# Attention with weights normalised ahead, values stationary in two column halves, and the output produced already turned

## The chip, the cores and the metric

The kernel runs on one core of a Trainium2 chip. The metric is device time in microseconds of one execution, the median of three runs: 2170.8 us (2170.42 to 2171.66).

## The reference

A decoder trunk of two layers on 256 tokens, width 2048, all in fp32. In each layer:

```
p   = RMSNorm(x) @ w_in                      # q | k | v | z | xBC | dt
A   = attention(q, k, v)                     # window 128, 16 heads of 64, 4 k/v heads
S   = Mamba-2 mixer(z, xBC, dt)              # conv, SiLU, chunked scan, gate, grouped RMSNorm
x   = x + concat([A, S]) @ w_out
x   = x + SwiGLU(RMSNorm(x))
```

The part that the change touches is the end of attention. With scores `s` (scaled, with distance penalty and mask) and a learned sink for each head:

```
m     = max(max_j s_j, sink)
p     = exp(s - m)
probs = p / (sum_j p_j + exp(sink - m))
out   = probs @ v
```

Queries come in two blocks of 128. Block 0 sees keys 0 to 127; block 1 sees keys 0 to 255. So one head has 3 tiles of 128x128 weights.

## The kernel before

All large products (w_in, w_out, gate, up, down) are split into a high and a low fp32r part, three products each. Weights stream from HBM in "pairs" (two tiles of 128 rows, 512 columns, 512 KB). For each pair SyncE loads it, ScalarE writes the high part (`split`, L839), VectorE the low part (`split_lo`, L1079), and TensorE runs 12 matmuls on it (`products`, L502). A ring of four buffers ties these together: ScalarE may split pair n when product n-4 is done.

Everything else is written out by hand into this stream: each engine has one loop over the pairs `p` of a layer, and a list of conditions on `p` says which small piece of work follows pair p on that engine. Each engine works strictly in that order, so the order of the calls in these loops is the schedule.

Attention runs at pairs 56 to 74, for eight pairs of heads a = 0 to 7, while the last projections of w_in (pairs to 71) and the first of w_out (pairs 72 on) are multiplied. Before the change, for head pair a:

- TensorE, behind pair 56+2a: `scores` (L628), both heads, each in its own half of the array's rows (64 rows), into PSUM banks 6 and 7.
- VectorE: `score` (L1208) adds the distance penalty, takes the maxima and forms the differences.
- ScalarE: `exps` (L936) exponentiates in place, four activations of 128 or 256 elements, and one for the sinks.
- TensorE, behind pair 58+2a: `turn_p` (L645), six 128x128 transposes of the weights into banks 4 and 5; ScalarE and VectorE copy one bank each to `pT` (`p_out`, L944 and L1225).
- TensorE, behind pair 59+2a: `weigh_v` (L655), six matmuls with the turned weights stationary and 65 columns moving: the 64 of the values and a column of ones, which gives the sum of the weights. Result in bank 6, queries on the partitions.
- VectorE: `normalise` (L1229) adds the sinks' terms, takes the reciprocal and scales 256 elements into `ao`.
- TensorE, behind pair 61+2a: `turn_ao` (L671), two transposes into bank 7, so that the output has its features on the partitions.
- ScalarE `ao_hi` (L948) and VectorE `ao_lo` (L1240) write the high and low part for w_out.

Pieces with other purposes lie in the same stretch: `turn_qk` 2 (eight transposes for query heads 8 to 15), ScalarE's evacuation of the gate columns (`evacuate`, L880, behind pairs 63 and 71), GpSimd's `gate` (L464), whose first product is over 128x1024 elements (L469), ScalarE's `gate_squares` (L952), and TensorE's `turn_g` (L677), the transposes of the gated mixer output.

Of the kernel before, what the change touches and what calls it, by code (L numbers as in the profile page):

```python
# [26 lines left out]
P = 128  # L27
N = 512
# [11 lines left out]
def hybrid_decoder(nc, x, attn_norm_w, w_in, q_norm_w, k_norm_w, sinks, conv_w, conv_b, dt_bias, a_log,  # L40
# [70 lines left out]
    with ctx:  # L111
# [74 lines left out]
        vaug = sb("vaug", [P, T, HKV, HEAD + 1])  # L186
        mx = sb("mx", [P, 4, 2, T])
        es = sb("es", [P, 2, 2, T])
        den = sb("den", [P, 2, 2, T])
# [36 lines left out]
        ao = under("ao", [P, 2, T, P])  # L226
# [38 lines left out]
        pT_act, pT_dve, pv_psum, ao_ready = sem("pT_act"), sem("pT_dve"), sem("pv_psum"), sem("ao_ready")  # L265
        aoT_psum, ma_hi, ma_lo = sem("aoT_psum"), sem("ma_hi"), sem("ma_lo")
# [85 lines left out]
        def _(pool):  # L352
# [36 lines left out]
            once(pool.memset(vaug[:, :, :, HEAD:HEAD + 1], 1.0))  # L389
# [105 lines left out]
        def _(pe):  # L495
# [119 lines left out]
            def turn_qk(layer, k):  # L615
                pe.wait_ge(qk_scaled, layer * 3 + (k + 1))
                if k == 2:
                    pe.wait_ge(pT_act, layer * 8 + 1)
                    pe.wait_ge(pT_dve, layer * 8 + 1)
# [6 lines left out]
                turned(4, tiles, qkT_psum)  # L626

            def scores(layer, a):  # L628
                pe.wait_ge(qkT_ready, layer * 3 + (2 if a < 4 else 3))
                if a == 0:  # L630
                    pe.wait_ge(y_ready, layer * 8 + 8)
                if a == 1:
                    pe.wait_ge(sc_ready, layer * 8 + 1)
                if a >= 2:
                    pe.wait_ge(ao_ready, layer * 8 + (a - 1))
                if a >= 3:
                    pe.wait_ge(ma_lo, layer * 8 + (a - 2))
                for half in range(2):
                    rows, j = slice(half * HEAD, (half + 1) * HEAD), 2 * a // Q_PER_KV
                    nc.tensor.matmul(ps[:, 6 + half, 0:P], qT[rows, a, 0:P], kT[rows, j, 0:P], start=True, stop=True)  # L640
                    last = nc.tensor.matmul(ps[:, 6 + half, P:3 * P], qT[rows, a, P:2 * P], kT[rows, j, :],  # L641
                                            start=True, stop=True)
                last.then_inc(sc_psum, 1)

            def turn_p(layer, a):  # L645
                pe.wait_ge(p_ready, layer * 8 + (a + 1))
                if a == 1:
                    pe.wait_ge(qkT_ready, layer * 3 + 3)
                if a:
                    pe.wait_ge(pT_act, layer * 8 + a)  # L650
                    pe.wait_ge(pT_dve, layer * 8 + a)
                turned(4, [(half * N + i * P, sc[:, a % 2, half, i * P:(i + 1) * P])
                           for half in range(2) for i in range(3)], pT_psum)

            def weigh_v(layer, a):  # L655
                pe.wait_ge(pT_act, layer * 8 + (a + 1))
                pe.wait_ge(pT_dve, layer * 8 + (a + 1))
                if a < 7:
                    pe.wait_ge(sc_ready, layer * 8 + (a + 2))
                else:  # L660
                    pe.wait_ge(ao_ready, layer * 8 + 7)
                w = HEAD + 1
# [8 lines left out]
            def turn_ao(layer, a):  # L671
                pe.wait_ge(ao_ready, layer * 8 + (a + 1))
                if a >= 6:
                    pe.wait_ge(ma_lo, layer * 8 + a)
                turned(7, [(t * P, ao[:, a % 2, t, :]) for t in range(T)], aoT_psum)
# [35 lines left out]
            for layer in range(DEPTH):  # L711
# [7 lines left out]
                for g in range(G_IN):  # L719
# [6 lines left out]
                    for q in range(PPG):  # L726
# [20 lines left out]
                        if p in (43, 51, 59):  # L747
# [3 lines left out]
                        if 59 <= p and p % 2:  # L751
                            weigh_v(layer, (p - 59) // 2)
                        if 61 <= p and p % 2:
                            turn_ao(layer, (p - 61) // 2)
                        if 56 <= p and p % 2 == 0:
                            scores(layer, (p - 56) // 2)
                        if 58 <= p and p % 2 == 0:
                            turn_p(layer, (p - 58) // 2)

                for n in range(DCH):  # L760
# [4 lines left out]
                    for q, r in enumerate(OUT_ROWS):  # L765
# [65 lines left out]
        def _(act):  # L831
# [48 lines left out]
            def evacuate(layer, g):  # L880
# [11 lines left out]
                for t in range(T):  # L892
                    last = nc.scalar.activation(stage[:, g % 2, t, 0:width], ps[:, in_bank(layer, g) + t, 0:width],
                                                ACT.Silu if g >= 7 else ACT.Copy, scale=rs[:, t:t + 1])
                    if g == 4:
                        last = nc.scalar.activation(vaug[:, t, :, 0:HEAD], ps[:, in_bank(layer, g) + t, width:N]
                                                    .rearrange("p (h d) -> p h d", d=HEAD), ACT.Copy, scale=rs[:, t:t + 1])
# [21 lines left out]
            def scale_qk(layer, k):  # L919
                act.wait_ge(qkT_psum, layer * 3 + (k + 1))  # L920
                for b in range(2):
                    dst = kT[:, 2 * b:2 * b + 2, :] if k == 0 else qT[:, 4 * (k - 1) + 2 * b:4 * (k - 1) + 2 * b + 2, :]
                    last = nc.scalar.activation(dst, ps[:, 4 + b, :].rearrange("p (a c) -> p a c", a=2), ACT.Copy,
# [24 lines left out]
            def ao_hi(layer, a):  # L948
                act.wait_ge(aoT_psum, layer * 8 + (a + 1))
                nc.scalar.copy(m_hi[:, a, :], ps[:, 7, 0:TOK]).then_inc(ma_hi, 1)  # L950
# [38 lines left out]
            for layer in range(DEPTH):  # L989
                base = layer * PAIRS  # L990
                for p in range(PAIRS):
# [29 lines left out]
                    if p in (43, 51, 59):  # L1021
# [10 lines left out]
                    if 58 <= p < 74 and p % 2 == 0:  # L1032
                        p_out(layer, (p - 58) // 2)
                    if 61 <= p < 75 and p % 2:
                        ao_hi(layer, (p - 61) // 2)
                    if p in (63, 71):
                        evacuate(layer, p // 8)
                    if p == 74:
                        ao_hi(layer, 7)
                    if p in (64, 72):  # L1040
                        gate_squares(layer, (p - 64) // 8)
                    if p in (73, 76):
                        g_hi(layer, (p - 73) // 3)
# [27 lines left out]
        def _(dve):  # L1071
# [157 lines left out]
            def normalise(layer, a):  # L1229
                dve.wait_ge(pv_psum, layer * 8 + (a + 1))  # L1230
                if a >= 2:
                    dve.wait_ge(aoT_psum, layer * 8 + (a - 1))
                pv = ps[:, 6, 0:2 * T * (HEAD + 1)].rearrange("p (h t e) -> p h t e", h=2, t=T)
                own.done(v_.tensor_tensor(den[:, 0, :, :], pv[:, :, :, HEAD], es[:, a % 2, :, :], ALU.add))
                own.done(v_.reciprocal(den[:, 1, :, :], den[:, 0, :, :]))
                v_.tensor_tensor(ao[:, a % 2, :, :].rearrange("p t (h d) -> p h t d", h=2), pv[:, :, :, 0:HEAD],
                                 den[:, 1, :, :].unsqueeze(3).broadcast_to([P, 2, T, HEAD]), ALU.mult) \
                    .then_inc(ao_ready, 1)

            def ao_lo(layer, a):  # L1240
                dve.wait_ge(ma_hi, layer * 8 + (a + 1))
                v_.tensor_tensor(m_lo[:, a, :], ps[:, 7, 0:TOK], m_hi[:, a, :].bitcast(F32), ALU.subtract) \
# [53 lines left out]
            for layer in range(DEPTH):  # L1296
                base = layer * PAIRS
                for p in range(PAIRS):
                    if 58 <= p < 72 and p % 2 == 0:
                        score(layer, (p - 56) // 2)  # L1300
                        p_out(layer, (p - 58) // 2)
# [25 lines left out]
                    if p == 72:  # L1327
                        p_out(layer, 7)
                    if 59 <= p < 75 and p % 2:
                        normalise(layer, (p - 59) // 2)  # L1330
                    if 61 <= p < 75 and p % 2:
                        ao_lo(layer, (p - 61) // 2)
                    if p == 74:
                        ao_lo(layer, 7)
                    if p in (73, 76):
                        g_lo(layer, (p - 73) // 3)
# [46 lines left out]
```

## Time and profile before

| | before |
|---|---|
| median of 3 runs | 2170.8 us |
| profiled execution: its time | 2170.57 us |
| profiled execution: its span | 2168.8 us |
| TensorE busy | 2156.2 us (99%) |
| TensorE weight loads | 1940.1 us (89%) |
| VectorE busy | 1198.4 us (55%) |
| ScalarE busy | 1001.6 us (46%) |
| GpSimd busy | 112.7 us (5%) |
| TensorE's granted clock, mean | 0.999 |
| the stretch with attention, layer 0 | 201.97 to 280.39 us: 78.42 us |
| the same, layer 1 | 1278.35 to 1356.79 us: 78.44 us |

In the profile PE is TensorE (matmuls), DVE VectorE, ACT ScalarE, POOL GpSimd. Matmuls overlap, so the distance between the starts of two rows of a timeline says what the first one costs, not its busy time. Two records stand for each fp32 matmul (two passes), one for a transpose and for each fp32r matmul.

### The profile page before, as it was taken

What the parts mean: (1) busy time and instruction counts of PE and PEld (TensorE: products, weight loads), DVE (VectorE), ACT (ScalarE), POOL (GpSimd) and SP (SyncE); (2) the same over time, 40 slices, a digit from 0 to 9 for tenths busy, and PEclk for the clock granted to TensorE, in tenths of its full rate; (3) what the DMA queues carried; (4) which work ended last, traced back from release to release, by engine and by line L of the source; (5) the groups of instructions that cost most, each with busy time, mean ns of one, the idle gap of its engine ahead of it and who ended that gap; (6) DMA issues with size and microseconds to landing.
All of it is one profiled execution on the core that took longest, in us unless ns stands there. A gap on an engine that the chain in (4) does not pass through costs nothing.

```text
span 2168.8 us, 33054 instructions
## 1 busy us (share of the span) xinstructions
PE 2156.2 (99%) x14202; PEld 1940.1 (89%) x14202; DVE 1198.4 (55%) x1360; ACT 1001.6 (46%) x1250; POOL 112.7 (5%) x157
## 2 busy tenths in 40 slices
PE   9999999999999999999999999999999999999999
PEld 7888888999999999888888887889999999988887
DVE  5866655555555555444467666555555555554443
ACT  5555655444444444434445556444444444443332
POOL 2023110000000000000000222000000000000000
PEclk9999999999999999999999999999999999999999
DMA  7554355666666666555556543566666666666663
GB/s 218 175 165 128 120 173 177 202 193 195 192 193 194 194 195 193 186 192 186 187 162 183 155 119 127 180 187 193 193 194 193 194 194 194 195 193 201 199 200 129
DMA packets 202882, 392.69 MB, mean 181 GB/s; under 512 B 12224, under 2 KB 12592, under 8 KB 202736
## 3 DMA queue, kind: packets, MB, share of 16 engines
q1 hardware_dynamic: 201952, 388.67, 58.6%
q0 software_dynamic: 784, 1.90, 0.4%
q8 instruction: 112, 1.84, 0.3%
q14 instruction: 34, 0.28, 0.0%
HBM read 388.43 MB, written 2.10 MB: 180 GB/s over the span
## 4 chain that ended last, share of the span: by engine, by line
PE 98%; ACT 1%; issue 0%; POOL 0%; SPq 0%; DMA 0%; DVE 0%; DVEq 0%; ACTq 0%
PE ps L502 48%; PE ps L690 44%; PE ps L511 2%; PE ps L604 1%; PE ps L553 0%; PE ps L668 0%; PE ps L667 0%; PE ps L640 0%; PE ps L641 0%; PE ps L666 0%; POOL ys L469 0%; DMA vrows<-in_k_norm_w_dram 0%; PE ps L609 0%; PE ps L612 0%; PE ps L595 0%
## 5 line engine op out<-in xcount | busy, mean ns | idle before, releaser
L1079 DVE TENSOR_TENSOR w_lo<-raw,w_hi 128x1024 fp32r<-128x1024 f32 x736 | 906.8, 1234 | 826.9 <-ACT w_hi L839 826.0
L839 ACT CAST w_hi<-raw 128x1024 fp32r<-128x1024 f32 x736 | 772.9, 1050 | 962.9 <-PE ps L690 526.2
L690 PE MATMUL ps<-h_hi,w_hi 128*128 128x256 f32 x2816 | 777.8, 276 | 0.0
L690 PE MATMUL ps<-h_hi,w_lo 128*128 128x256 f32 x2816 | 777.4, 276 | 0.0
L690 PE MATMUL ps<-h_lo,w_hi 128*128 128x256 f32 x2816 | 777.4, 276 | 0.0
L690 PEld LDWEIGHTS ps<-h_lo,w_hi 128*128 128x128 f32 x2816 | 528.5, 188 | 0.1
L690 PEld LDWEIGHTS ps<-h_hi,w_hi 128*128 128x128 f32 x2816 | 528.5, 188 | 0.1
L690 PEld LDWEIGHTS ps<-h_hi,w_lo 128*128 128x128 f32 x2816 | 528.6, 188 | 0.0
L502 PE MATMUL ps<-w_hi,f_hi 128*128 128x512 f32 x960 | 300.8, 394 | 0.0
L502 PE MATMUL ps<-w_hi,f_lo 128*128 128x512 f32 x960 | 299.4, 393 | 0.0
L502 PE MATMUL ps<-w_lo,f_hi 128*128 128x512 f32 x960 | 299.0, 392 | 0.0
L502 PEld LDWEIGHTS ps<-w_lo,f_hi 128*128 128x128 f32 x960 | 180.2, 188 | 41.2
L502 PEld LDWEIGHTS ps<-w_hi,f_lo 128*128 128x128 f32 x960 | 180.2, 188 | 40.9
L502 PEld LDWEIGHTS ps<-w_hi,f_hi 128*128 128x128 f32 x960 | 178.6, 188 | 38.9
L502 PE MATMUL ps<-w_hi,h_hi 128*128 128x512 f32 x576 | 188.1, 407 | 0.0
L502 PE MATMUL ps<-w_hi,h_lo 128*128 128x512 f32 x576 | 179.7, 393 | 0.0
L502 PE MATMUL ps<-w_lo,h_hi 128*128 128x512 f32 x576 | 179.6, 393 | 0.0
L502 PEld LDWEIGHTS ps<-w_lo,h_hi 128*128 128x128 f32 x576 | 108.4, 188 | 24.7
L502 PEld LDWEIGHTS ps<-w_hi,h_lo 128*128 128x128 f32 x576 | 108.2, 188 | 24.5
L502 PEld LDWEIGHTS ps<-w_hi,h_hi 128*128 128x128 f32 x576 | 103.3, 189 | 18.9 <-DVE w_lo L1079 0.7
L413 POOL TENSOR_TENSOR rsv<-xsum,numbers 128x2 f32<-128x2 f32 x4 | 1.0, 249 | 941.2 <-DVE xsum L1099 941.2
L1170 DVE SCALAR_TENSOR_TENSOR acc<-ps,vecs,acc 128x255 f32<-128x255 f32 (+2 forms) x96 | 46.2, 482 | 3.4
(193 smaller groups left out, 964.0 us busy)
## 6 DMA issues: line engine op xcount, KB each, us to landing
raw<-in_w_gate_dram SPq DMA_DIRECT2D x176, 512.0 KB, 3.6
raw<-in_w_up_dram SPq DMA_DIRECT2D x176, 512.0 KB, 3.6
raw<-in_w_down_dram SPq DMA_DIRECT2D x176, 512.0 KB, 4.6
raw<-in_w_in_dram SPq DMA_DIRECT2D x144, 512.0 KB, 3.6
raw<-in_w_out_dram SPq DMA_DIRECT2D x64, 512.0 KB, 4.6
out_dram<-xr SPq DMA_DIRECT2D x4, 512.0 KB, 6.1
xr<-in_x_dram POOLq DMA_DIRECT2D x3, 512.0 KB, 6.2
xr<-in_x_dram SPq DMA_DIRECT2D x1, 512.0 KB, 4.7
```

Of the source, the lines that this page charges most:

```text
L413: own.done(pool.tensor_tensor(v, total, const(MEANS.index(n)), ALU.mult))
L502: done = nc.tensor.matmul(ps[:, bank + t, :], lhs[:, rows + k, t * P:(t + 1) * P], w[:, slot, k, :], start=(first and k == 0 and w is w_hi ...
L511: done = nc.tensor.transpose(ps[0:src.shape[1], bank + at // N, at % N:at % N + src.shape[0]], src, ident[0:src.shape[0], 0:src.shape[0]])
L604: nc.tensor.matmul(ps[:, 7, 2 * P + k * HEAD:2 * P + (k + 1) * HEAD], decay[:, u % 2, k, :], xdt[:, u % 2, k * HEAD:(k + 1) * HEAD], start ...
L690: done = nc.tensor.matmul(ps[:, bank + m // 2, m % 2 * TOK:(m % 2 + 1) * TOK], w[:, slot, k, m * P:(m + 1) * P], h[:, rows + k, :], start= ...
L839: nc.scalar.copy(split_buffers(pair % PAIRS)[0][:, slot, :, :], raw[:, slot, :, :]).then_inc(hi_split, 1)
L1079: v_.tensor_tensor(lo[:, slot, :, :], raw[:, slot, :, :], hi[:, slot, :, :].bitcast(F32), ALU.subtract).then_inc(lo_split, 1)
L1170: ins = v_.scalar_tensor_tensor(acc[:, m, s:TOK], u[:, 0:TOK - s], tap(CONV_W - 1 - s), acc[:, m, s:TOK], ALU.mult, ALU.add)
```

## The change

- The sums of the weights come from the exponentials (`accum_out` into `p_total`); the column of ones is gone, and `vaug` becomes `vtok`.
- `normalise` runs before the weights are turned: it scales the weights themselves, in place, 768 elements for each head pair.
- `turn_p` moves from even to odd pairs (59+2a), `weigh_v` from odd to even (60+2a). Its operands change places: values stationary (64 columns), turned weights moving (256 and 128 columns); the two heads go to partitions 0 to 63 and 64 to 127 of bank 4.
- The result has its features on the partitions, so `turn_ao` and `ao` are gone; `ao_hi` and `ao_lo` read bank 4.
- Bank 4 is shared by turned weights and output, so `turn_p` of pair a waits for `ma_lo` of pair a-1, and `turn_g` 0 for that of pair 6. `turn_qk` 2 goes to banks 6 and 7.
- `turn_g` 0 moves from behind pair 73 to behind pair 72; `p_out` on VectorE to behind the split.

```
             def turn_p(layer, a):
-                pe.wait_ge(p_ready, layer * 8 + (a + 1))
-                if a == 1:
-                    pe.wait_ge(qkT_ready, layer * 3 + 3)
-                if a:
-                    pe.wait_ge(pT_act, layer * 8 + a)
-                    pe.wait_ge(pT_dve, layer * 8 + a)
+                pe.wait_ge(p_scaled, layer * 8 + (a + 1))
+                if a == 7:
+                    pe.wait_ge(mg_lo, layer * 4 + 2)
+                elif a:
+                    pe.wait_ge(ma_lo, layer * 8 + a)
                 turned(4, ...)

             def weigh_v(layer, a):
                 pe.wait_ge(pT_act, layer * 8 + (a + 1))
                 pe.wait_ge(pT_dve, layer * 8 + (a + 1))
                 j = 2 * a // Q_PER_KV
-                for half in range(2):
-                    o = [ps[:, 6, (half * T + t) * w:(half * T + t + 1) * w] for t in range(T)]
-                    nc.tensor.matmul(o[0], pT[:, half, 0:P], vaug[:, 0, j, :], start=True, stop=True)
-                    nc.tensor.matmul(o[1], pT[:, half, P:2 * P], vaug[:, 0, j, :], start=True, stop=False)
-                    last = nc.tensor.matmul(o[1], pT[:, half, 2 * P:3 * P], vaug[:, 1, j, :], start=False, stop=True)
+                for keys in range(T):
+                    for half in range(2):
+                        last = nc.tensor.matmul(ps[half * HEAD:(half + 1) * HEAD, 4, keys * P:TOK], vtok[:, keys, j, :],
+                                                pT[:, half, keys * TOK:TOK + keys * P], start=(keys == 0),
+                                                stop=(keys == T - 1))
                 last.then_inc(pv_psum, 1)

             def turn_g(layer, z):
                 pe.wait_ge(g_normed, layer * 4 + 2 * (z + 1))
-                if z:
-                    pe.wait_ge(mg_lo, layer * 4 + 2)
+                if z == 0:
+                    pe.wait_ge(ma_lo, layer * 8 + 7)
+                else:
+                    pe.wait_ge(ma_lo, layer * 8 + 8)

   ScalarE, exps:
-                        nc.scalar.activation(v, v, ACT.Exp, bias=mx[:, 2, half, t:t + 1])
+                        nc.scalar.activation(v, v, ACT.Exp, bias=mx[:, 2, half, t:t + 1],
+                                             accum_out=p_total[:, a % 2, half, t:t + 1])

   VectorE, normalise:
+                dve.wait_ge(p_ready, layer * 8 + (a + 1))
+                own.done(v_.tensor_tensor(den[:, 0, :, :], p_total[:, a % 2, :, :], es[:, a % 2, :, :], ALU.add))
                 own.done(v_.reciprocal(den[:, 1, :, :], den[:, 0, :, :]))
+                for t in range(T):
+                    v = sc[:, a % 2, :, t * P:(2 * t + 1) * P]
+                    last = v_.tensor_tensor(v, v, den[:, 1, :, t:t + 1].broadcast_to([P, 2, (t + 1) * P]), ALU.mult)
+                last.then_inc(p_scaled, 1)

   VectorE, the loop over pairs:
+                    if 58 <= p < 74 and p % 2 == 0:
+                        normalise(layer, (p - 58) // 2)
                     if 58 <= p < 72 and p % 2 == 0:
                         score(layer, (p - 56) // 2)
-                        p_out(layer, (p - 58) // 2)
                     if base + p + LEAD < ALL:
                         split_lo(base + p + LEAD)
...
                     if 59 <= p < 75 and p % 2:
-                        normalise(layer, (p - 59) // 2)
-                    if 61 <= p < 75 and p % 2:
-                        ao_lo(layer, (p - 61) // 2)
+                        p_out(layer, (p - 59) // 2)
+                    if 60 <= p < 76 and p % 2 == 0:
+                        ao_lo(layer, (p - 60) // 2)

   TensorE, behind pairs 72 to 76:
                         if p == 72:
+                            weigh_v(layer, 6)
+                            turn_g(layer, 0)
+                        if p == 73:
                             turn_p(layer, 7)
-                        if p == 73:
+                        if p == 74:
                             weigh_v(layer, 7)
-                            turn_ao(layer, 6)
-                            turn_g(layer, 0)
-                        if p == 74:
-                            turn_ao(layer, 7)
                         if p == 76:
                             turn_g(layer, 1)
```

ScalarE's loop follows: `p_out` behind the exponentials in odd pairs, `ao_hi` in even ones, the first `g_hi` at pair 72.

## Rows read from the trace of the kernel before

**Rows 1.** The page, busy time of each engine with its share and instructions.

```profile
PE 2156.2 (99%) x14202; PEld 1940.1 (89%) x14202; DVE 1198.4 (55%) x1360; ACT 1001.6 (46%) x1250; POOL 112.7 (5%) x157
```

**Rows 2.** Waits of TensorE: line, released by: us in total, times, longest.

```profile
PE ps L666 <- issue: 1.8, 2, 0.9
```

**Rows 3.** Timeline of TensorE, one frame: start, busy us, line, shape, count.

```profile
226.67 0.50 PE L640 MATMUL ps<-kT,qT 64*128 64x128 f32 x4
...
228.16 0.71 PE L502 MATMUL ps<-w_hi,h_hi 128*128 128x512 f32 x2
...
231.03 0.33 PE L666 MATMUL ps<-vaug,pT 128*128 128x65 f32 x2
...
232.46 0.71 PE L502 MATMUL ps<-w_hi,h_hi 128*128 128x512 f32 x2
...
235.39 0.50 PE L640 MATMUL ps<-kT,qT 64*128 64x128 f32 x4
```

**Rows 4.** Timeline of TensorE, the first head pairs of layer 0.

```profile
201.97 0.50 PE L640 MATMUL ps<-kT,qT 64*128 64x128 f32 x4
202.29 0.61 PE L641 MATMUL ps<-kT,qT 64*128 64x256 f32 x4
202.83 0.73 PE L502 MATMUL ps<-w_hi,h_hi 128*128 128x512 f32 x2
...
208.53 0.50 PE L640 MATMUL ps<-kT,qT 64*128 64x128 f32 x4
...
212.89 1.03 PE L511 MATMUL ps<-ident,stage 128*128 128x128 f32 x8
...
217.97 0.50 PE L640 MATMUL ps<-kT,qT 64*128 64x128 f32 x4
```

**Rows 5.** Timeline of TensorE, from scores 7 to the last output turning.

```profile
262.02 0.50 PE L640 MATMUL ps<-kT,qT 64*128 64x128 f32 x4
...
270.65 0.82 PE L511 MATMUL ps<-ident,sc 128*128 128x128 f32 x6
271.23 0.71 PE L502 MATMUL ps<-w_hi,f_hi 128*128 128x512 f32 x2
...
280.52 0.71 PE L502 MATMUL ps<-w_hi,f_hi 128*128 128x512 f32 x2
```

**Rows 6.** Timeline of TensorE, an undivided fp32 product of 256 columns.

```profile
143.69 0.65 PE L609 MATMUL ps<-xde,btok 128*128 128x256 f32 x2
```

**Rows 7.** Timeline of VectorE in the frame of rows 3.

```profile
227.66 1.02 DVE L1214 SCALAR_TENSOR_TENSOR sc<-dist,ps 128x384 f32<-128x384 f32 x2 [2.37 <-PE ps L641]
...
230.10 0.55 DVE L1227 COPY pT<-ps 128x384 f32<-128x384 f32 x1
230.57 2.35 DVE L1079 TENSOR_TENSOR w_lo<-raw,w_hi 128x1024 fp32r<-128x1024 f32 x2
232.84 0.15 DVE L1234 TENSOR_TENSOR den<-ps,es 128x4 f32<-128x4 f32 x1
```

**Rows 8.** Timelines of VectorE and TensorE, the stall at scores 5.

```profile
244.02 0.42 DVE L1242 TENSOR_TENSOR f_lo<-ps,f_hi 128x256 fp32r<-128x256 f32 x1 [1.19 <-ACT f_hi L950]
...
244.59 0.50 PE L640 MATMUL ps<-kT,qT 64*128 64x128 f32 x4 [0.41 <-DVE f_lo L1242]
```

**Rows 9.** Timeline of ScalarE: copy of turned weights, reading a running sum, evacuation.

```profile
228.44 0.48 ACT L946 COPY pT<-ps 128x384 f32<-128x384 f32 x1 [3.08 <-PE ps L511]
...
238.51 0.18 ACT L956 ACTIVATION_READ_ACCUMULATOR stage<-ys 128x1 f32 x1
...
268.48 1.28 ACT L893 ACT_TABLE_LOAD   x1
...
270.93 1.05 ACT L839 CAST w_hi<-raw 128x1024 fp32r<-128x1024 f32 x1
```

**Rows 10.** Timelines of GpSimd and VectorE behind the second gate evacuation.

```profile
271.12 2.40 POOL L469 TENSOR_TENSOR ys<-ys,stage 128x1024 f32<-128x1024 f32 x1 [26.06 <-ACT stage L893]
...
272.01 2.59 DVE L1079 TENSOR_TENSOR w_lo<-raw,w_hi 128x1024 fp32r<-128x1024 f32 x1 [2.67 <-ACT w_hi L839]
```

More of the change, by code:

```diff
@@ L184, in hybrid_decoder @@
         dte = sb("dte", [P, HS])
-        vaug = sb("vaug", [P, T, HKV, HEAD + 1])
+        vtok = sb("vtok", [P, T, HKV, HEAD])
         mx = sb("mx", [P, 4, 2, T])
         es = sb("es", [P, 2, 2, T])
+        p_total = sb("p_total", [P, 2, 2, T])
         den = sb("den", [P, 2, 2, T])
@@ L225, in hybrid_decoder @@
         dx = under("dx", [P, 2, GW])
-        ao = under("ao", [P, 2, T, P])
         xde = under("xde", [P, GW])
@@ L388, in _ @@
                 once(pool.memset(numbers[:, i:i + 1], value))
-            once(pool.memset(vaug[:, :, :, HEAD:HEAD + 1], 1.0))
             load_x(pool, 2)
@@ L617, in turn_qk @@
                 if k == 2:
-                    pe.wait_ge(pT_act, layer * 8 + 1)
-                    pe.wait_ge(pT_dve, layer * 8 + 1)
+                    pe.wait_ge(sc_ready, layer * 8 + 2)
                 elif k == 1:
@@ L625, in turn_qk @@
                     tiles = chunk_tiles(lambda t: stage[:, k % 2, t, :])
-                turned(4, tiles, qkT_psum)
+                turned(6 if k == 2 else 4, tiles, qkT_psum)
             def scores(layer, a):
-                pe.wait_ge(qkT_ready, layer * 3 + (2 if a < 4 else 3))
+                pe.wait_ge(qkT_ready, layer * 3 + (2 if a < 2 else 3))
                 if a == 0:
                     pe.wait_ge(y_ready, layer * 8 + 8)
-                if a == 1:
[L633 to L637, printed above, removed]
+                else:
+                    pe.wait_ge(sc_ready, layer * 8 + a)
                 for half in range(2):
@@ L657, in weigh_v @@
                 pe.wait_ge(pT_dve, layer * 8 + (a + 1))
[L658 to L662, printed above, removed]
-                j = 2 * a // Q_PER_KV
-                for half in range(2):
-                    o = [ps[:, 6, (half * T + t) * w:(half * T + t + 1) * w] for t in range(T)]
-                    nc.tensor.matmul(o[0], pT[:, half, 0:P], vaug[:, 0, j, :], start=True, stop=True)
-                    nc.tensor.matmul(o[1], pT[:, half, P:2 * P], vaug[:, 0, j, :], start=True, stop=False)
-                    last = nc.tensor.matmul(o[1], pT[:, half, 2 * P:3 * P], vaug[:, 1, j, :], start=False, stop=True)
-                last.then_inc(pv_psum, 1)
[L671 to L675, printed above, removed]
+                j = 2 * a // Q_PER_KV
+                for keys in range(T):
[3 more added lines that the diff above has]
+                                                stop=(keys == T - 1))
+                last.then_inc(pv_psum, 1)
             def turn_g(layer, z):
                 pe.wait_ge(g_normed, layer * 4 + 2 * (z + 1))
-                if z:
-                    pe.wait_ge(mg_lo, layer * 4 + 2)
+                if z == 0:
+                    pe.wait_ge(ma_lo, layer * 8 + 7)
+                else:
+                    pe.wait_ge(ma_lo, layer * 8 + 8)
                 turned(4, chunk_tiles(lambda t: ys[:, t, z * N:(z + 1) * N]), gT_psum, 2)
@@ L746, in _ @@
                             conv_out(layer, p // 8 - 1)
-                        if p in (43, 51, 59):
+                        if p in (43, 51):
                             turn_qk(layer, (p - 43) // 8)
@@ L750, in _ @@
                             (scan_a, scan_b)[p % 2](layer, (p - 40) // 2)
[L751 to L754, printed above, removed]
                         if 56 <= p and p % 2 == 0:
                             scores(layer, (p - 56) // 2)
-                        if 58 <= p and p % 2 == 0:
-                            turn_p(layer, (p - 58) // 2)
+                        if 59 <= p and p % 2:
+                            turn_p(layer, (p - 59) // 2)
+                        if 60 <= p and p % 2 == 0:
+                            weigh_v(layer, (p - 60) // 2)
+                        if p == 59:
+                            turn_qk(layer, 2)
                 for n in range(DCH):
@@ L895, in evacuate @@
                     if g == 4:
-                        last = nc.scalar.activation(vaug[:, t, :, 0:HEAD], ps[:, in_bank(layer, g) + t, width:N]
+                        last = nc.scalar.activation(vtok[:, t, :, :], ps[:, in_bank(layer, g) + t, width:N]
                                                     .rearrange("p (h d) -> p h d", d=HEAD), ACT.Copy, scale=rs[:, t:t + 1])
@@ L922, in scale_qk @@
                     dst = kT[:, 2 * b:2 * b + 2, :] if k == 0 else qT[:, 4 * (k - 1) + 2 * b:4 * (k - 1) + 2 * b + 2, :]
-                    last = nc.scalar.activation(dst, ps[:, 4 + b, :].rearrange("p (a c) -> p a c", a=2), ACT.Copy,
+                    last = nc.scalar.activation(dst, ps[:, (6 if k == 2 else 4) + b, :].rearrange("p (a c) -> p a c", a=2), ACT.Copy,
                                                 scale=vecs[:, V_K:V_K + 1] if k == 0 else qw[:, :])
@@ L948, in ao_hi @@
             def ao_hi(layer, a):
-                act.wait_ge(aoT_psum, layer * 8 + (a + 1))
-                nc.scalar.copy(m_hi[:, a, :], ps[:, 7, 0:TOK]).then_inc(ma_hi, 1)
+                act.wait_ge(pv_psum, layer * 8 + (a + 1))
+                nc.scalar.copy(m_hi[:, a, :], ps[:, 4, 0:TOK]).then_inc(ma_hi, 1)
             def gate_squares(layer, z):
@@ L1020, in _ @@
                         to_tokens(layer, p // 8 - 1)
-                    if p in (43, 51, 59):
+                    if p in (43, 51):
                         scale_qk(layer, (p - 43) // 8)
@@ L1031, in _ @@
                         exps(layer, (p - 57) // 2)
-                    if 58 <= p < 74 and p % 2 == 0:
-                        p_out(layer, (p - 58) // 2)
-                    if 61 <= p < 75 and p % 2:
-                        ao_hi(layer, (p - 61) // 2)
+                    if 59 <= p < 75 and p % 2:
+                        p_out(layer, (p - 59) // 2)
+                    if p == 59:
+                        scale_qk(layer, 2)
+                    if 60 <= p < 76 and p % 2 == 0:
+                        ao_hi(layer, (p - 60) // 2)
                     if p in (63, 71):
                         evacuate(layer, p // 8)
-                    if p == 74:
-                        ao_hi(layer, 7)
+                    if p in (72, 76):
+                        g_hi(layer, (p - 72) // 4)
                     if p in (64, 72):
                         gate_squares(layer, (p - 64) // 8)
-                    if p in (73, 76):
-                        g_hi(layer, (p - 73) // 3)
                     if p in (81, 89, 97, 105):
@@ L1229, in normalise @@
             def normalise(layer, a):
[L1230 to L1234, printed above, removed]
+                dve.wait_ge(p_ready, layer * 8 + (a + 1))
+                own.done(v_.tensor_tensor(den[:, 0, :, :], p_total[:, a % 2, :, :], es[:, a % 2, :, :], ALU.add))
                 own.done(v_.reciprocal(den[:, 1, :, :], den[:, 0, :, :]))
-                v_.tensor_tensor(ao[:, a % 2, :, :].rearrange("p t (h d) -> p h t d", h=2), pv[:, :, :, 0:HEAD],
-                                 den[:, 1, :, :].unsqueeze(3).broadcast_to([P, 2, T, HEAD]), ALU.mult) \
-                    .then_inc(ao_ready, 1)
+                for t in range(T):
+                    v = sc[:, a % 2, :, t * P:(2 * t + 1) * P]
+                    last = v_.tensor_tensor(v, v, den[:, 1, :, t:t + 1].broadcast_to([P, 2, (t + 1) * P]), ALU.mult)
+                last.then_inc(p_scaled, 1)
             def ao_lo(layer, a):
                 dve.wait_ge(ma_hi, layer * 8 + (a + 1))
-                v_.tensor_tensor(m_lo[:, a, :], ps[:, 7, 0:TOK], m_hi[:, a, :].bitcast(F32), ALU.subtract) \
+                v_.tensor_tensor(m_lo[:, a, :], ps[:, 4, 0:TOK], m_hi[:, a, :].bitcast(F32), ALU.subtract) \
                     .then_inc(ma_lo, 1)
@@ L1326, in _ @@
                         score(layer, 0)
-                    if p == 72:
-                        p_out(layer, 7)
                     if 59 <= p < 75 and p % 2:
-                        normalise(layer, (p - 59) // 2)
-                    if 61 <= p < 75 and p % 2:
-                        ao_lo(layer, (p - 61) // 2)
[L1333 to L1336, printed above, removed]
+                        p_out(layer, (p - 59) // 2)
+                    if 60 <= p < 76 and p % 2 == 0:
+                        ao_lo(layer, (p - 60) // 2)
+                    if p in (72, 76):
+                        g_lo(layer, (p - 72) // 4)
                     if P_OUT <= p < P_FF and p % 8 == 7:
```

6 lines of the change are left out of this document (2 added, 4 removed).

## The prediction

> **What bounds the kernel now.** I read the busy shares first: TensorE is busy for 2156.2 of 2168.8 us, 99% [rows 1], so only what lengthens or shortens TensorE's own stream can move the time. Then the waits of TensorE: in the attention part there are two kinds, one in each layer, 0.9 us ahead of the last head pair's value product [rows 2] and about half a microsecond once at a score block [rows 8]. So the changed part is to be read from the timeline of TensorE, and, since the change puts new waits into it, from those of VectorE, ScalarE and GpSimd beside it.
>
> I number head pairs 0 to 7. In TensorE's timeline each block of attention work stands between runs of 12 projection products (one pair of weight tiles). One "frame" of two such runs carries one head pair, and is 8.72 us long, from 226.67 to 235.39 [rows 3]: scores and weight turning 1.49, run 2.87, value product and output turning 1.43, run 2.93. That adds up to 8.72; TensorE doesn't wait in it.
>
> **The change on TensorE, at no wait.** Scores with nothing behind them take 0.86 (201.97 to 202.83) [rows 4]; turning the weights by itself 0.58 (270.65 to 271.23) [rows 5]; eight more transposes, each 0.11 by the row of eight (1.03, less the 0.27 of the last one's tail, over 7), 0.87 [rows 4]. What goes is the value product with the output turning, 1.43 [rows 3]. What comes is a value product whose cost no row shows; I call it W. It has two steps for each head, of 256 and of 128 moving columns, each in two passes (the records of fp32 matmuls come in twos). The score block has just that shape (128 and 256 columns, two heads, two passes): its 256-column steps start 0.32 after its first row and end 0.54 later [rows 4]. There the heads lie in two row halves of the array and run beside each other: one after the other they would take twice 0.32 plus 0.54, 1.7, where the row shows 0.86. If the two column halves do the same, W is what the score block is, 0.86 with entering and leaving the divided array. If they run in turn, it adds four passes of 256 (0.22 each, half of 0.54 less some 0.1 for leaving) and four of 128 (0.11): 1.32, and 0.2 for changing over: 1.52. If the passes don't overlap their loads either, the undivided 256-column product gives the end: 0.65 for its two passes [rows 6], so 1.3 and 0.65 for both heads, 1.95. From below I have no row under 0.7 (the same passes with no change-over). I take 0.86, by the score block.
>
> A frame without waits would then be 0.86 + W + 2.87 + 0.58 + 2.93 = 7.24 + W = 8.10, 0.6 less than now.
>
> The Trainium skill, "TensorEngine Tiling (Array Packing)", section "Key Properties", says that changing the tiling mode drains the engine, which speaks against a block that goes from row halves to column halves and back. The rows agree in kind: the run ahead of a score block is 2.93 where the other is 2.87, and W already has its change-over in it. By that rule alone, with one more drain of about 0.1 in each of 16 blocks, the sum would be 1.6 higher where no wait hides it.
>
> **The new wait.** Turning the weights of pair a now waits until the output of pair a-1 is wholly out of bank 4, that is for the low part on VectorE. VectorE's order in that step is: normalise, score, split one weight tile, then that low part. From the start s of a score block [rows 3, 7]: VectorE starts its score at s + 0.99 (226.67 to 227.66), which takes 2.44 to its successor (230.10), a split takes 1.14 (half of 230.57 to 232.84), and from the start of the low part to TensorE's next block 0.57 (244.02 to 244.59 [rows 8]). That is s + 5.14, and some 0.06 for a first load that can't be prefetched: s + 5.20. TensorE is there at s + 0.86 + W + 2.87 = s + 3.73 + W. So it waits as long as W is under 1.47, and a frame becomes 5.20 + 0.58 + 2.93 = 8.71, which is what it is today. With W = 0.86 the stall is 0.61 and takes the whole gain of a frame. Queued behind the waiting transposes is the whole projection stream.
>
> **What fits beside it.** Normalising ahead costs VectorE sum and reciprocal, some 0.2 each by the old sum's 0.15 [rows 7], and two products over 256 and 512 elements, at the split's rate (1.14 for 1024) about 0.9; together 1.3. It lies behind the previous pair's copy, ends near s - 0.9 and has 1.8 of cover before the next score; without cover each 0.1 would move the chain by 0.1. Four running sums on ScalarE add at most 0.18 each, 0.7; the exponentials themselves (768 elements at the copy's 0.48 for 384) 1.6 [rows 9]. So weights are ready by s + 3.5 + 2.3 = s + 5.8, about when the transposes of the pair before can be copied out (s + 6.1). Both hide. The removed memset lies on GpSimd, busy 5% of the time [rows 1], at the program's start: nothing.
>
> **Head of the stretch.** From scores 1 to scores 2 it is 9.44 now (208.53 to 217.97) [rows 4]. After: 0.86 + 2.87 + (0.58 + 0.87, six and eight transposes) + 2.93 = 8.11, a gain of 1.33. The wait there fits: VectorE is through with scores 1 at 208.53 + 0.99 + 2.44 and 0.15 for the normalising ahead of it, 212.1; the transposes that need its banks come at 208.53 + 3.73 + 0.58 = 212.8.
>
> **Frames 2 to 7.** Now 44.05 (217.97 to 262.02), with one half-microsecond stall behind the gate's evacuation. After, five frames of 8.71 = 43.55, and 0.2 once: in frame 4 ScalarE is free of the evacuation at s + 0.2 and of the gate squares, which wait for GpSimd, at s + 4.4; then a split (1.0), a table load (1.28 [rows 9]), exponentials (1.9) and VectorE's normalising (1.3) end at s + 9.9, where the next score wants to start at 8.71 + 0.99 = s + 9.7. Together 43.75. Gain 0.30.
>
> **The tail** is where it gets dearer. Now from scores 7 to the run behind pair 7's output turning it is 18.50 (262.02 to 280.52) [rows 5]. After: call x = s + 8.71 the point where value product 6 starts. Behind it stand the first gate transposes, which now need output 6 out of bank 4, with no projection run between. ScalarE: copy of weights 6 starts at s + 5.20 + 0.58 + 0.28 (228.16 to 228.44), takes 0.4, then table load and evacuation 2.45 (268.48 to 270.93) [rows 9]: free at x + 0.20, then a split, 1.0, then the output's high part, ready about x + 1.6. VectorE has a split first, ready to go at x + 1.3. But GpSimd's gate product starts 0.19 after ScalarE is free (271.12), at x + 0.39, and takes 2.40. In the trace the split that starts inside that product takes 2.59, not 1.23, and ends 1.08 after it [rows 10]; I expect the same, so the split is over at x + 3.8, and TensorE goes on 0.57 + 0.06 later, at x + 4.43. Then 0.87 of transposes, a run, weights 7, a run, and W: 8.71 + 4.43 + 0.87 + 2.87 + 0.58 + 2.93 + 0.86 = 21.25. That loses 2.75. If GpSimd doesn't block, the split is over 1.4 earlier and the loss is 1.3.
>
> The Trainium skill, "SBUF — State Buffer", section "SBUF: two separate sides", has VectorE with two SBUF inputs and GpSimd lock a shared port pair for a whole instruction; the 2.59 agrees. By that rule the new normalising products, which have two SBUF inputs, can be held as well; in the steady frames GpSimd is idle, so this changes no term.
>
> **Sum.** A layer: -1.33 - 0.30 + 2.75 = +1.12; two layers +2.2. The profiled execution took 2170.57 (span 2168.8), 0.2 under the median of 2170.8. So 2172.8 in its terms, and 2173.0 against the median.
>
> **Rivals.** (1) The column halves run in turn: slower. W is 1.52 to 1.95, over the 1.47 from which it decides; each of six frames grows by 0.05 to 0.48, value product 7 by 0.66 to 1.09, product 6 hides in the tail's wait. A layer +1.0 to +4.0 more, in all 2175 to 2181, 2178 in the middle. For it: no row shows column halves, and each streams all 128 rows, twice the data of a row half. Against: the score rows. The Trainium skill, "TensorE: Matmul & The Clock Gate", Part 3, has column tiles overlap as row tiles do; no row here shows it. (2) The low part isn't late, because VectorE's chain is 0.6 shorter than I add up: frames of 8.10, 0.6 less in six frames and 0.2 once, 3.9 a layer: 2165, faster. Against it stands the order of VectorE's queue, each duration of which has a row. (3) The tail's stall is only the short one: 2.8 less in all, 2170, no change.
>
> **Chances.** The forecast with (3) 0.65, its own range 2169.5 to 2175.5; (1) 0.2; (2) 0.1; 0.05 for something else. Within 0.2% (4.3 us, about what can be told from no change here) are nearly all of the first and a little of (1): 0.63. Faster: (2) and a tail, 0.14. Slower: most of (1), and a longer stall somewhere, 0.23. The range, 2166 to 2180, leaves out about one in ten on either side together.
>
> **What would show it.** Right: the value product has 64 stationary columns, and its two halves start within a few hundredths of each other; frames stay at 8.7 with TensorE idle 0.6 ahead of the turned weights, released by VectorE's low part; the first gate transposes wait 3 us or more, behind a split of about 2.4; scores 2 come 1.3 earlier than now, relative to scores 1. Wrong: value products over 1.5 (rival 1), no idle time ahead of turned weights (rival 2), or a stall at a score block because VectorE is late with the one before.

## The result, and the profile after

The changed kernel takes 2176.63 us, median of 15 runs (2175.09 to 2177.32), against 2170.61 (2169.89 to 2171.66) for the kernel before: 6.0 us more, a ratio of 1.0026 with a 95% interval of 1.0018 to 1.0034. It is slower. The prediction had taken 0.2% (4.3 us) as the bound of "no change"; 6.0 us is over that, though the lower end of the interval is not. The page and the waits of TensorE:

```profile
PE 2152.3 (99%) x14106; PEld 1926.3 (89%) x14106; DVE 1210.5 (56%) x1376; ACT 1007.4 (46%) x1314; POOL 110.3 (5%) x156
```

```profile
PE ps L510 <- DVE f_lo L1226: 13.0, 14, 3.5
```

TensorE is busy 3.9 us less than in [rows 1], and the span is 6.5 us longer (2175.3 against 2168.8). The second line holds all the waits that are new: 13.0 us in 14 waits, each for VectorE's low part of an output, the longest 3.5. Fourteen are seven in each layer: six ahead of turned weights, which I call the frames' waits, and one in the tail. The waits that they replace were 2.6 us in all ([rows 2], and 0.4 once in each layer at a score block [rows 8]).

TensorE's timeline of the changed kernel, layer 0: first the head, then the last frame (compare [rows 3, 4]):

```profile
208.52 0.50 PE L634 MATMUL ps<-kT,qT 64*128 64x128 f32 x4
...
212.28 0.81 PE L510 MATMUL ps<-ident,sc 128*128 128x128 f32 x6
212.97 1.06 PE L510 MATMUL ps<-ident,stage 128*128 128x128 f32 x8
216.71 0.50 PE L634 MATMUL ps<-kT,qT 64*128 64x128 f32 x4
...
225.38 0.50 PE L634 MATMUL ps<-kT,qT 64*128 64x128 f32 x4
```

```profile
260.59 0.50 PE L634 MATMUL ps<-kT,qT 64*128 64x128 f32 x4
...
261.45 0.87 PE L656 MATMUL ps<-pT,vtok 128*64 128x256 f32 x8
262.25 0.73 PE L501 MATMUL ps<-w_hi,h_hi 128*128 128x512 f32 x2
...
265.72 0.85 PE L510 MATMUL ps<-ident,sc 128*128 128x128 f32 x6 [0.41 <-DVE f_lo L1226]
266.33 0.70 PE L501 MATMUL ps<-w_hi,f_hi 128*128 128x512 f32 x2
...
269.27 0.87 PE L656 MATMUL ps<-pT,vtok 128*64 128x256 f32 x8
```

The value product (L656) costs 0.80, from 261.45 to 262.25, where the old one with the output's turning cost 1.43. But the turned weights stand behind a wait in each frame (0.41 idle, and the end of the matmul ahead counts as busy), and a frame is 260.59 to 269.27, 8.68: within 0.04 of the old 8.72. VectorE in the frame that begins at 225.38:

```profile
226.37 1.02 DVE L1200 SCALAR_TENSOR_TENSOR sc<-dist,ps 128x384 f32<-128x384 f32 x2 [1.72 <-PE ps L635]
...
228.82 1.22 DVE L1065 TENSOR_TENSOR w_lo<-raw,w_hi 128x1024 fp32r<-128x1024 f32 x1
229.96 0.42 DVE L1226 TENSOR_TENSOR f_lo<-ps,f_hi 128x256 fp32r<-128x256 f32 x1
...
231.89 0.15 DVE L1217 TENSOR_TENSOR den<-p_total,es 128x4 f32<-128x4 f32 x1
...
232.29 1.03 DVE L1221 TENSOR_TENSOR sc<-sc,den 128x256 f32<-128x256 f32 x2
```

VectorE's score starts 0.99 behind the score block, its successor (the split) 2.45 later, the low part another 1.14 later, and TensorE goes on 0.56 after that (230.52): the chain of the prediction, link by link. The normalising (231.89 to 233.32) ends 1.7 ahead of the next score.

The tail, TensorE from the wait to the run behind value product 7 (compare [rows 5]), then the other engines in it, and the granted clock (a row ends with clock, DMA share and GB/s, so it is the third number from the right):

```profile
273.66 1.94 PE L510 MATMUL ps<-ident,ys 128*128 128x128 f32 x8 [3.52 <-DVE f_lo L1226]
275.25 1.20 PE L501 MATMUL ps<-w_hi,f_hi 128*128 128x512 f32 x2
276.25 1.05 PE L501 MATMUL ps<-w_hi,f_lo 128*128 128x512 f32 x2
...
279.91 0.82 PE L510 MATMUL ps<-ident,sc 128*128 128x128 f32 x6
...
284.23 0.72 PE L501 MATMUL ps<-w_hi,f_hi 128*128 128x512 f32 x2
```

```profile
269.55 1.04 ACT L824 CAST w_hi<-raw 128x1024 fp32r<-128x1024 f32 x1
270.49 0.38 ACT L936 CAST f_hi<-ps 128x256 fp32r<-128x256 f32 x1
...
269.74 2.35 POOL L468 TENSOR_TENSOR ys<-ys,stage 128x1024 f32<-128x1024 f32 x1 [26.99 <-ACT stage L878]
...
270.63 2.54 DVE L1065 TENSOR_TENSOR w_lo<-raw,w_hi 128x1024 fp32r<-128x1024 f32 x1 [2.11 <-ACT w_hi L824]
273.10 0.41 DVE L1226 TENSOR_TENSOR f_lo<-ps,f_hi 128x256 fp32r<-128x256 f32 x1
```

```profile
269.00:272.00 3.00, 1.14 (x10) 0.49 (x8) 1.37 (x1) 1.87 (x4) 2.26 (x1) 1.00 0.27 94
272.00:275.00 3.00, 1.34 (x7) 1.38 (x8) 1.51 (x2) 0.22 (x1) 0.09 (x1) 0.56 0.18 57
275.00:279.00 4.00, 4.00 (x12) 3.23 (x11) 1.73 (x4) 3.98 (x13) 0.71 (x3) 0.50 0.31 93
```

The output's high part is there at 270.87. Its low part starts at 273.10, because VectorE's split ahead of it lies 2.54 us, most of it beside GpSimd's product. So TensorE does nothing for 3.52 us. In that idle time its granted clock falls to the lower level, 1.2 GHz (it is 1.00 from 271 to 272 and 0.50 from 273 to 279), and stays there for the eight transposes and most of the run behind them: two matmuls take 0.85 (276.25 to the next at 277.10), where they take 0.46 at 2.4 GHz. From 273.66 to 279.91 it is 6.25, where 0.87 + 2.87 = 3.74 were due: 2.51 lost to the clock. In layer 1 the same wait (3.53) is followed by 1353.84 to 1359.11, 5.27: 1.53 lost.

```profile
1353.84 1.45 PE L510 MATMUL ps<-ident,ys 128*128 128x128 f32 x8 [3.53 <-DVE f_lo L1226]
```

```profile
1349.00:1353.00 4.00, 1.32 (x11) 0.57 (x9) 2.17 (x1) 2.07 (x4) 2.35 (x1) 1.00 0.27 95
1353.00:1357.00 4.00, 3.16 (x13) 2.81 (x14) 2.32 (x6) 2.49 (x9) 0.00 (x0) 0.67 0.42 131
```

There the clock falls later: it is still 1.00 through the whole wait and from 1353 to 1354, and 0.69 from 1354 to 1355, when the transposes are already running. Less of the work then lies at the lower level. The clock can thus fall behind a wait, when TensorE is busy again.

### The profile page after: what moved, and what is told of

It is laid out like the page before. It is cut to its first block, busy times and chain, and to the rows that moved or that the text cites. A ratio compares the mean times of both kernels' runs of the same rounds, so it can differ in the third digit from the quotient of the medians.

```text
span 2175.3 us, 32925 instructions
## 1 busy us (share of the span) xinstructions
PE 2152.3 (99%) x14106; PEld 1926.3 (89%) x14106; DVE 1210.5 (56%) x1376; ACT 1007.4 (46%) x1314; POOL 110.3 (5%) x156
## 4 chain that ended last, share of the span: by engine, by line
PE 95%; DVE 2%; ACT 2%; issue 0%; POOL 0%; SPq 0%; DMA 0%; DVEq 0%; ACTq 0%
PE ps L501 46%; PE ps L676 44%; PE ps L510 2%; DVE w_lo L1065 1%; PE ps L603 1%; DVE mx L1204 0%; DVE sc L1200 0%; PE ps L552 0%; ACT stage L878 0%; ACT w_hi L824 0%; PE ps L635 0%; PE ps L634 0%; ACT L878 0%; POOL ys L468 0%; DMA vrows<-in_k_norm_w_dram 0%
```

## Experiments

All times stand against the 2176.6 of the changed kernel; the kernel before was run beside them and gave 2170.5.

**filler.** Is it the idle time that drops the clock, and what does that cost?

```
                             weigh_v(layer, 6)
+                            pe.wait_ge(sc_ready, layer * 8 + 8)
+                            for _ in range(14):
+                                nc.tensor.matmul(ps[:, 7, 0:P], ident[:, :], ident[:, :], start=True, stop=True)
                             turn_g(layer, 0)
```

> Changed kernel, with 14 idle matmuls (identity by identity, 3.1 us) put between value product 6 and the first gate transposes, where TensorE waited 3.5 us and its granted clock then fell. Theory (the clock fell because TensorE stood idle that long, and the half clock cost 2.4 us in layer 0 and 1.4 in layer 1, over the stall itself): the clock stays at its upper level, the gate transposes start as late as before, 2176.6 - 3.8 = 2172.8 us. Rival (the fall comes from the column-half products or from chance, and has nothing to do with the wait): no change, 2176.6, clock 0.996.

Measured 2172.61 (2172.06 to 2173.09, 10 runs). The filling, the transposes and the clock behind them:

```profile
269.97 3.39 PE L762 MATMUL ps<-ident 128*128 128x128 f32 x28
273.56 1.06 PE L510 MATMUL ps<-ident,ys 128*128 128x128 f32 x8 [0.20 <-DVE f_lo L1229]
```

```profile
273.00:277.00 4.00, 3.79 (x23) 3.18 (x22) 2.08 (x6) 2.77 (x11) 0.00 (x0) 1.00 0.43 131
```

The transposes start as late as before (4.39 behind the start of value product 6 both times), the clock is 1.00, and 4.0 us are gone. So the clock fell because TensorE stood still, and that cost 4.0 over the waits themselves. With it out of the way the time is 2.1 above the kernel before: the sum of the prediction was 2.2. The Trainium skill, "TensorE: Matmul & The Clock Gate", Part 1, says that the clock is throttled by default and released by activity; the rows agree.

**gbank.** The tail's wait removed at its cause: the first gate transposes don't need bank 4.

```
                 if z == 0:
-                    pe.wait_ge(ma_lo, layer * 8 + 7)
+                    pe.wait_ge(sc_ready, layer * 8 + 8)
...
-                turned(4, chunk_tiles(...), gT_psum, 2)
+                turned(4 if z else 6, chunk_tiles(...), gT_psum, 2)
   ScalarE's and VectorE's copies of these transposes read the same banks; turn_p 7 waits for ma_lo 7
```

> Changed kernel, with the first gate transposes in banks 6 and 7 instead of 4 and 5, so that they don't wait for the output of pair 6. Theory (the tail's wait and the clock's fall behind it are all of the loss in the tail; value products and frames stay as they are): the tail from scores 7 falls from 23.6 and 22.6 us to 17.8 in both layers, 2176.6 - 10.7 = 2165.9 us. Rival (the wait only moves: weights 7 now wait for the low part of output 6, which is behind a split held by GpSimd): 1 to 3 us of the gain come back in each layer, 2168 to 2172.

Measured 2165.64 (2164.97 to 2166.72, 10 runs): 11.0 less, as the theory had it (10.7). In the profile the tail from scores 7 is 17.49 in layer 0 (261.59 to 279.08), and TensorE's waits for the low part are the twelve of the frames: none came in place of the tail's.

**lofirst.** VectorE's order, in frames and tail.

```
                     if 58 <= p < 72 and p % 2 == 0:
                         score(layer, (p - 56) // 2)
+                    if 60 <= p < 76 and p % 2 == 0:
+                        ao_lo(layer, (p - 60) // 2)
                     if base + p + LEAD < ALL:
                         split_lo(base + p + LEAD)
...
-                    if 60 <= p < 76 and p % 2 == 0:
-                        ao_lo(layer, (p - 60) // 2)
```

> Changed kernel, with VectorE writing the output's low part ahead of the split of the same step instead of behind it, in all frames and in the tail. Theory (VectorE's order sets each frame: 0.61 us of wait in six frames and 0.5 once; in the tail the low part then comes 2.2 us earlier, and the idle time of 1.3 us doesn't drop the clock): a layer gains 3.6 + 0.5 + 2.2 and 2.4 or 1.4 of clock, together 16.4: 2160.2 us. Rival (a frame is bound by something else close behind, such as VectorE being late with the next score or a split being late for its product): less than half of the 8.2 from the frames comes, 2164 to 2168.

Measured 2161.18 (2160.48 to 2161.3, 4 runs). The tail's wait in it:

```profile
266.95 1.06 PE L510 MATMUL ps<-ident,ys 128*128 128x128 f32 x8 [1.34 <-DVE f_lo L1226]
```

1.34 us, and the clock holds. 15.4 of the 16.4 came; the rest is a second limit in frame 5, which losteady shows.

**losteady.** The same edit at pairs 60 to 70 only, so that frames and tail are told apart.

> Changed kernel, with VectorE's low part ahead of the split in the frames only (pairs 60 to 70); the tail keeps its order. Theory (frames and tail are separate terms): six waits of 0.61 us and 0.5 once go in each layer, the tail with its 3.5 us wait and the fall of the clock stays: 2176.6 - 8.2 = 2168.4 us. Rival (earlier frames only make the tail wait longer): 2172 to 2175.

Measured 2169.75 (2166.37 to 2170.1, 10 runs). The median is 6.9 less than the changed kernel where I expected 8.2; the rival's 1.6 to 4.6 is excluded. In its profile no frame waits for the low part any more, and the two waits of the tail are there with 3.5 each:

```profile
PE ps L510 <- DVE f_lo L1226: 7.0, 2, 3.5
```

So the frames' waits were worth about 7 us, and they are a term of their own. 1.1 of the missing 1.3 us stand in the profile: five frames of a layer take 8.07 or 8.08, but frame 5 takes 8.66 (239.89 to 248.55 in layer 0), because ScalarE's exponentials come late in frame 4: value product 5 starts 0.31 late, behind ScalarE's copy of turned weights, and the next turned weights another 0.27, behind VectorE's low part.

```profile
241.06 0.87 PE L656 MATMUL ps<-pT,vtok 128*64 128x256 f32 x8 [0.23 <-ACT pT L932]
```

The six frames' stretches together are 3.54 shorter in layer 0 and 3.56 in layer 1, 7.1 in all, where the expectation had 8.2. The wait on VectorE's order had hidden a second, shorter one; the same frame takes 8.68 in lofirst. The clock falls behind both tail waits in this profile too, each time after TensorE has gone on, and the transposes and the run behind them take 5.25 in both layers, 1.5 over the 3.74.

**poollate.** Does GpSimd's product hold VectorE's split?

```
                     pool.wait_ge(y_ready, layer * 8 + 8)
+                    if z:
+                        pool.wait_ge(lo_split, layer * PAIRS + 76 + RING)
                     pool.tensor_tensor(ys[:, :, part], ...)
```

> Changed kernel, with GpSimd's second gate product waiting until VectorE has done the split that lay inside it. Theory (GpSimd holds that split for 1.3 us): the split takes 1.23 instead of 2.54 us, the wait ahead of the first gate transposes falls from 3.5 to 2.2 us, the clock doesn't fall behind so short a wait: 2176.6 - 2.6 - 3.8 = 2170.2 us. If the clock falls all the same: 2174. Rival (the split is long for another reason): 2176.6, split still 2.5.

Measured 2171.79, from 2169.37 to 2173.52 in 10 runs. VectorE, then TensorE in layer 0, then in layer 1:

```profile
270.58 1.23 DVE L1067 TENSOR_TENSOR w_lo<-raw,w_hi 128x1024 fp32r<-128x1024 f32 x1 [2.11 <-ACT w_hi L826]
```

```profile
272.28 1.11 PE L512 MATMUL ps<-ident,ys 128*128 128x128 f32 x8 [2.20 <-DVE f_lo L1228]
...
274.05 1.05 PE L503 MATMUL ps<-w_hi,f_lo 128*128 128x512 f32 x2
...
1350.08 1.06 PE L512 MATMUL ps<-ident,ys 128*128 128x128 f32 x8 [2.20 <-DVE f_lo L1228]
```

The split takes 1.23 and the wait is 2.20, 1.32 less: the blocking is shown, with its price. The same wait of 2.20 was followed by the lower clock in layer 0 (two matmuls in 0.86, 274.05 to 274.91) and not in layer 1 (0.47, 1351.44 to 1351.91). So neither of my two numbers was right alone; the median lies between them. The ten runs fall into three groups: 2169.4 to 2169.6 (mean clock 0.999), 2171.3 to 2172.0 (0.998 or 0.999) and 2173.5 (0.997). The profiled one is of the middle group. That would fit no fall, a fall in one layer and a fall in both, but only the middle group has a trace.

**doublew.** Is a value product in front of a wait free?

```
-                for keys in range(T):
+                for keys in (0, 1, 0, 1):
                     for half in range(2):
```

> Changed kernel, with every value product computed twice (the second time over the first). By TensorE's stream alone it costs 16 times 0.65 us, 10.4: 2187. Theory (six of eight products in each layer lie in front of a wait of 0.61 on VectorE's low part, the seventh in front of one of 3.5): a frame grows by 0.05, product 7 by 0.65, product 6 by nothing, together 1.9; and the idle time in the tail falls from 3.5 to 2.9 us, which may keep the clock up, 3.8 at most: 2174.7 to 2178.5 us.

Measured 2175.54 (2174.11 to 2177.28, 10 runs): double value products, 10.4 us of TensorE's stream, make it no slower (the median is 1.1 lower, within the spread of both). One frame of it:

```profile
216.59 0.50 PE L634 MATMUL ps<-kT,qT 64*128 64x128 f32 x4
...
217.45 1.52 PE L656 MATMUL ps<-pT,vtok 128*64 128x256 f32 x16
221.80 0.82 PE L510 MATMUL ps<-ident,sc 128*128 128x128 f32 x6
225.28 0.50 PE L634 MATMUL ps<-kT,qT 64*128 64x128 f32 x4
```

8.69 us, against 8.67 with single products (216.71 to 225.38). The wait was 0.61 long, and the second product fills it. In this profile the tail's wait is 2.9 and the clock is up behind it in both layers, which pays for what product 7 costs. But the profiled run is one of five at 2174.1 to 2174.3 (mean clock 0.999); the other five took 2176.8 to 2177.3 at 0.997 or 0.998. So in about half of the runs the clock seems to have fallen behind the same wait; none of those has a trace.

**both.** The two edits together, gbank and lofirst.

> The two edits together: first gate transposes in banks 6 and 7, and VectorE's low part ahead of the split. Theory: frames of 8.07 us, no wait in the tail, 2160.2 - 2.6 = 2157.6 us, which is faster than the kernel before by 13. Rival (with both waits gone VectorE or ScalarE is too full at the end of the stretch and another wait takes their place): no better than the low part alone, 2160 or more.

Measured 2158.5 (2158.34 to 2159.04, 4 runs), ratio to the kernel before 0.9946 with an interval of 0.9932 to 0.9961. Frame, then tail:

```profile
224.55 0.50 PE L634 MATMUL ps<-kT,qT 64*128 64x128 f32 x4
...
232.63 0.50 PE L634 MATMUL ps<-kT,qT 64*128 64x128 f32 x4
...
265.50 0.87 PE L654 MATMUL ps<-pT,vtok 128*64 128x256 f32 x8
266.30 1.09 PE L510 MATMUL ps<-ident,ys 128*128 128x128 f32 x8
...
270.03 0.82 PE L510 MATMUL ps<-ident,sc 128*128 128x128 f32 x6
```

8.08 for a frame (predicted without waits: 8.10), and 4.53 in the tail from value product 6 to weights 7, which was 10.64 (269.27 to 279.91).

**samehalf.** What the column halves are worth, tried on the version without waits.

```
-                for keys in range(T):
-                    for half in range(2):
-                        last = nc.tensor.matmul(ps[half * HEAD:(half + 1) * HEAD, 4, keys * P:TOK], ...
+                for half in range(2):
+                    for keys in range(T):
+                        last = nc.tensor.matmul(ps[0:HEAD, 4, half * TOK + keys * P:(half + 1) * TOK], ...
```

> The version with both edits, which has no waits left in the frames, with both heads' value products in the same column half of the array, one head after the other (the second head's output goes to columns 256 to 511 of the bank, where nobody reads it, so half of the attention output is wrong). Theory (the two column halves run beside each other, and that is worth the second head's streaming time): each value product takes 0.65 us longer, 2158.5 + 10.4 = 2168.9 us. Rival (the halves gain little from running beside each other, the product is short because it has few passes): under 0.2 each, 2158.5 to 2162.

Measured 2167.42 (2166.79 to 2168.85, 10 runs), 8.9 more than 2158.5.

```profile
217.47 1.51 PE L654 MATMUL ps<-pT,vtok 128*64 128x256 f32 x8
```

The same eight passes are busy 1.51 instead of 0.87. So the halves do run beside each other, and save 0.64 for each head pair; 16 times that would be 10.2. Of the 1.3 that are missing, 1.1 are the wait behind ScalarE's late exponentials that losteady has too, once in each layer: in the version with both edits frame 5 takes 8.65 (240.70 to 249.35) instead of 8.08. In samehalf that frame is 8.69 (242.69 to 251.38) like the others; the longer product covers the wait.

## Why the prediction's range held and its sum missed

The range held the time, 2166 to 2180, and the sign was right. But the sum missed: +2.2 was added up and +6.0 measured, and the likeliest case's own range, 2169.5 to 2175.5, did not hold the time. That the wide range held it was luck: its upper part stood there for rival 1, column halves in turn (2175 to 2181), which the runs refute. Step by step:

- **W, the cost of the new value product.** Taken as 0.86 by the score block, measured 0.80. Rival 1 (halves in turn, 1.52 to 1.95) fell; samehalf shows what it would have cost, 1.45 (217.47 to 218.92). The change-over between tiling modes that the Trainium skill ("TensorEngine Tiling (Array Packing)", "Key Properties") warns of is in that 0.80 and adds nothing beyond it: a frame without waits is 8.08 where 8.10 was added up.
- **The wait in the frames.** Predicted 0.61 and a frame of 8.71; measured 0.60 and 8.68 (8.68 against 8.08 without it). The mechanism was right, and rival 2 with it fell. The 0.06 for a first load that I had added to VectorE's chain is in no row: TensorE goes on at s + 5.14 (225.38 to 230.52). It cancels against the 0.06 by which W was too high. Once in a layer the wait was more than I said: TensorE waits about 0.5 longer in frame 5, not 0.2. The path was the predicted one (gate squares, split, table load, exponentials and normalising in frame 4), but it ends at s + 10.2 instead of s + 9.9, so VectorE's next score starts 1.52 behind the score block (242.74 to 244.26) and not 0.99.
- **What fits beside it.** The 1.6 for the exponentials does not follow from the copy's 0.48 for 384 elements, which gives 1.0; with their running sums and the sinks they take 1.96 in the changed kernel (264.14 to 266.10) where I had 2.3. It hides either way.
- **Head.** Predicted 8.11, measured 208.52 to 216.71, 8.19. Frames 2 to 7: predicted 43.75, measured 216.71 to 260.59, 43.88.
- **The tail's wait.** Predicted x + 4.43 for the first gate transposes, measured 273.66 - 269.27 = 4.39; GpSimd's hold on the split in it predicted 1.4, measured 1.32 by poollate. Rival 3 fell.
- **What failed: the sum of the tail.** Predicted 21.25 from scores 7 on, measured 260.59 to 284.23, 23.64. The terms behind the wait, "0.87 of transposes, a run", were taken at the durations of the rows before, all of them at a granted clock of 1.00. I had worked out an idle time of over 3 us and did not ask what it does to the clock: the term was put at nothing. The missing term is the 2.51 of layer 0 and 1.53 of layer 1. With it the prediction's sum gives 2.2 + 4.0 = 6.2, and the medians differ by 6.0.

The chances: I gave 0.23 to slower. Part of that belonged to this mechanism, which stood in no rival; it was in "a longer stall somewhere" by luck rather than by argument.

## What to carry to other kernels

When a product gets shorter on a full TensorE, look for the wait that the change itself adds: a shared bank, and behind it the place of the last reader in its engine's queue. Here a gain of 0.6 a frame was eaten by one split in front of one small subtraction, and one call moved ahead of the split and one pair of banks exchanged turned a loss of 6 us into a gain of 12. And a stall of two to four microseconds on a TensorE that is otherwise full may have to be priced twice, once for itself and once for the slower products behind it: here 1.5 to 2.5 us each time the clock fell.

## What was not expected of the hardware

- Behind 3.5 us of idle time the granted clock fell in both layers of the changed kernel and of losteady. Behind 2.20 us it fell in one layer and held in the other, in the same execution; behind 2.9 (doublew's profiled run) and 1.34 (lofirst) it held. So the length of the wait alone doesn't decide it in that span.
- In four of the five falls behind a tail wait that a trace shows (layer 1 of the changed kernel, both of losteady, one of poollate) the clock fell only after TensorE had gone on, and the transposes and the run behind them took 5.25 to 5.27 us, against 3.69 at the upper level in filler (273.56 to 277.25). Where it fell in the idle time (layer 0 of the changed kernel) they took 6.25.
- Filling an idle wait with products that nobody reads made the kernel 4.0 us faster.
- Matmuls with 64 stationary columns and 128 rows, one in each column half, ran beside each other in fp32, though each streams its own moving operand over all 128 rows: 0.80 for both heads against 1.45 one after the other (samehalf).
